# Hybrid RG-LRU and short-conv trunk on 8 cores: in the first group, GpSimd takes the cast and the square, ScalarE takes the conv's first tap, and the orders of the first stage are planned anew

## What was changed

It touches the RG-LRU of the first group alone (`g == 0`). GpSimd makes the bf16 cast of the conv output and the square of `a`, which were ScalarE's. ScalarE computes the conv's first tap from PSUM, with scale and bias by channel, which was VectorE's; VectorE adds the other three taps. GpSimd's weight transfers are now woven with its new work by an order of its own (`w` is a transfer; `a` to `d` are the casts and squares of tile and parity). The orders of PE, ACT and DVE, the slots of the weights (`FILLS`) and some places in the sequence of transfers (`FETCH_MOVES`) are set anew for the first stage.

```diff
--- before.py
+++ after.py
@@ -52,8 +52,8 @@
 
 
 PE_ORDER = (
-    "p6a6a1b6b0e7e4e2e6f4f3f7f2a3a4a0a7q1b0b1b2b6e7e5e3e3a2a3c4f0f7f2f3d7c1d0b4c2c3c6b5d1d2h3h4h0g1h7g4g3g0c2d3d5010700060407"
...
+    "p0a2a7b0b2e5e2e0e3f5f4q6f7f6a1a2a5a4c3b6b7c5b1b7c0a2a3c1e6e7f2e0e3f6f1f0d7d2c3b4d0b5g6d1g2h7h6g2g4c2h4h5d0d6050307010203"
...
@@ -73,8 +73,8 @@
...
 )
 ACT_ORDER = (
-    "pppppzpaaaaabaababbbaabqqqqbbbbfaeaaaabebbbbbaaabababbgfcdhddddccccccdc0c000c000d000d0000d00c00ddccdcc0d0d00hdgddcddcdcc"
...
+    "pppppzpiijjaqqaqqbbbbbaaiaaibekfkajjbabegaababbabaalbblakabbccfcddchddcckllddc0c000000000d00000000cddddccd00c00ddccghcdc"
...
@@ -85,26 +85,30 @@
...
 )
 DVE_ORDER = (
-    "pppppppzpazpaaaaaababbbbbbbfeeeaaeaaaqqaqaqabqbqbfbbqbebqbffcececdccdcdcddcdedeedeeffffcffgffdcdcdccdcgd0dgc0c0g0dggd000"
...
+    "pppzzpppppapaaaaabbbbbbqqqqqqqfqaaeaaaacccccbbbbbebfeefefeecfffdddddedeeeecfffffcgcdddccdcgdghd0000ggg0000h0000h00000000"
...
+)
+POOL_ORDER = (
+    "wwwawwwwwbwwwawwwabbwwwabcdwwwwcdcdwdwwcwwwwwwwwwwwwwwwwwwwwwwwwwwwwwwwwwwwwwwwwwwwwwwwwwwwwwwwwwwwwwwwwwwwwwwwwwwwwwwww"
...
 )
 FILLS = (
-    "0123456789abcd0135246798c135bad0264798c135abd0264798c135abd0264798c135abd0264798c135a2674089cd57408d3574081ba29dc3574601"
...
+    "0123456789abcd031542687ab035c9d1462087ab359cd1462087ab359cd1462087ab359cd1462087ab3594602178ad50217d350217bc948da3052617"
...
 )
 
-FETCH_MOVES = ((3, 1), (3, 2), (7, 6), (9, 8), (176, 174), (177, 176), (216, 215), (11, 10), (29, 28), (73, 71), (73, 72), (77, 76), (81, 78), (81, 79), (82, 80), (82, 81), (165, 164), (167, 166), (176, 175), (178, 177), (9, 8), (14, 12), (20, 19))
+FETCH_MOVES = ((3, 1), (3, 2), (7, 6), (9, 8), (176, 174), (177, 176), (216, 215), (11, 10), (29, 28), (73, 71), (73, 72), (77, 76), (81, 78), (81, 79), (82, 80), (82, 81), (165, 164), (167, 166), (176, 175), (178, 177), (9, 8), (14, 12), (20, 19), (8, 7), (10, 9), (12, 11), (15, 14), (16, 15), (22, 21), (23, 22), (24, 23), (25, 24))
 
 POST_FOLD = ((3, 0, 2, 2), (5, 0, 4, 2), (5, 0, 1, 1), (6, 0, 6, 1))
 
@@ -372,8 +376,8 @@
         post_sq, y_done, pre_sq, ln_done, rstd_done = map(per_tile, ("post_sq", "y_done", "pre_sq", "ln_done", "rstd_done"))
         silu_done, cg_done, tap2_done = map(per_tile, ("silu_done", "cg_done", "tap2_done"))
         early_sq, early_ln, early_rstd = map(per_tile, ("early_sq", "early_ln", "early_rstd"))
-        xcb_done, gelu_done, tanh_done, a_done, sqrt_step, mult_done = map(
-            per_rg, ("xcb_done", "gelu_done", "tanh_done", "a_done", "sqrt_step", "mult_done"))
+        tap_done, xcb_done, gelu_done, tanh_done, a_done, mult_step = map(
+            per_rg, ("tap_done", "xcb_done", "gelu_done", "tanh_done", "a_done", "mult_step"))
         lam_done = sem("lam_done")
 
         fold_done, y_scaled, x_done, hn_done, halo_done, act_done = map(
@@ -775,11 +779,12 @@
                     xc, _, rb, xc_was, _, rb_was = rg_place(g, n, blk)
                     XC, RR, IG, AA = (cell_f32(c, 2) for c in (xc, rb, rb + 4, rb + 8))
                     XCB = cell_bf(xc + 4, 2)
-                    act.wait_ge(conv_done[n][p], 2 * i + 2)
-                    if xc_was:
-                        act.wait_ge(gates_mm[xc_was[0]][xc_was[1]], 4 * xc_was[2] + 4)
-                    act.activation(out=XCB[:, :, 0:sz], in_=XC[:, :, 0:sz], func=AF.Copy).then_inc(xcb_done[n][p], 1)
-                    yield at
+                    if g:
+                        act.wait_ge(conv_done[n][p], 2 * i + 2)
+                        if xc_was:
+                            act.wait_ge(gates_mm[xc_was[0]][xc_was[1]], 4 * xc_was[2] + 4)
+                        act.activation(out=XCB[:, :, 0:sz], in_=XC[:, :, 0:sz], func=AF.Copy).then_inc(xcb_done[n][p], 1)
+                        yield at
                     act.wait_ge(hgb_done, 2)
                     if rb_was:
                         act.wait_ge(rgg_done[rb_was[0]][rb_was[1]], rb_was[2] + 1)
@@ -798,15 +803,32 @@
                                        bias=HC[:, c:c + 1]).then_inc(a_done[n][p], 1)
                         yield at
                     v = RR[:, :, 0:sz]
-                    act.wait_ge(a_done[n][p], 2 * i + 2)
-                    act.activation(out=v, in_=AA[:, :, 0:sz], func=AF.Square).then_inc(sqrt_step[n][p], 1)
+                    if g:
+                        act.wait_ge(a_done[n][p], 2 * i + 2)
+                        act.activation(out=v, in_=AA[:, :, 0:sz], func=AF.Square).then_inc(mult_step[n][p], 1)
+                        yield at
+                    act.wait_ge(mult_step[n][p], 3 * i + 1)
+                    act.activation(out=v, in_=v, func=AF.Ln, scale=-1.0, bias=1.0).then_inc(mult_step[n][p], 1)
                     yield at
-                    act.wait_ge(sqrt_step[n][p], 2 * i + 1)
-                    act.activation(out=v, in_=v, func=AF.Ln, scale=-1.0, bias=1.0).then_inc(sqrt_step[n][p], 1)
+                    act.wait_ge(mult_step[n][p], 3 * i + 2)
+                    act.activation(out=v, in_=v, func=AF.Exp, scale=0.5, bias=LNHALF).then_inc(mult_step[n][p], 1)
                     yield at
-                    act.wait_ge(sqrt_step[n][p], 2 * i + 2)
-                    act.activation(out=v, in_=v, func=AF.Exp, scale=0.5, bias=LNHALF).then_inc(mult_done[n][p], 1)
-                    yield at
+
+            def tap(n, p):
+                for i in range(2):
+                    sz, blk = size(0, n), 2 * i + p
+                    xc, _, _, xc_was, _, _ = rg_place(0, n, blk)
+                    XC = cell_f32(xc, 2)
+                    for j in range(2):
+                        c, v = 2 * blk + j, 2 * i + j + 1
+                        act.wait_ge(rows_in, 16)
+                        if xc_was:
+                            act.wait_ge(xcb_done[xc_was[0]][xc_was[1]], xc_was[2] + 1)
+                            act.wait_ge(in_step[xc_was[0]][xc_was[1]], 4 * xc_was[2] + 1)
+                        act.wait_ge(rgx_mm[n][p], v)
+                        act.activation(out=XC[:, j, 0:sz], in_=PS[:, banks.of["rgx", n, p, v], HALO:HALO + sz], func=AF.Identity,
+                                       scale=pcol(c, R_RGCW + 3), bias=pcol(c, R_RGCB)).then_inc(tap_done[n][p], 1)
+                        yield (0, n, p, j)
 
             def gelu(n, p):
                 for i in range(2 * NGRP):
@@ -833,7 +855,8 @@
 
             weave("act", ACT_ORDER, {"0": main(0), "1": main(1), "p": early(0), "q": early(1), "z": constants(),
                                      "a": rg(0, 0), "b": rg(0, 1), "c": rg(1, 0), "d": rg(1, 1),
-                                     "e": gelu(0, 0), "f": gelu(0, 1), "g": gelu(1, 0), "h": gelu(1, 1)})
+                                     "e": gelu(0, 0), "f": gelu(0, 1), "g": gelu(1, 0), "h": gelu(1, 1),
+                                     "i": tap(0, 0), "j": tap(0, 1), "k": tap(1, 0), "l": tap(1, 1)})
 
         @block.vector
         def _(e):
@@ -1033,7 +1056,7 @@
                     hot = at + ("u",) if g == 0 else at
                     xc, _, _, xc_was, _, _ = rg_place(g, n, blk)
                     XC = cell_f32(xc, 2)
-                    if xc_was:
+                    if xc_was and g:
                         dve.wait_ge(in_step[xc_was[0]][xc_was[1]], 4 * xc_was[2] + 1)
                         dve.wait_ge(xcb_done[xc_was[0]][xc_was[1]], xc_was[2] + 1)
                     for j in range(2):
@@ -1041,8 +1064,11 @@
                         b = banks.of["rgx", n, p, 2 * i + j + 1]
                         dve.wait_ge(rows_in, 16)
                         dve.wait_ge(rgx_mm[n][p], 2 * i + j + 1)
-                        step.up(dve.tensor_scalar(XC[:, j, 0:tp], PS[:, b, HALO:HALO + tp], pcol(c, R_RGCW + 3), pcol(c, R_RGCB), op0=ALU.mult, op1=ALU.add))
-                        yield hot
+                        if g:
+                            step.up(dve.tensor_scalar(XC[:, j, 0:tp], PS[:, b, HALO:HALO + tp], pcol(c, R_RGCW + 3), pcol(c, R_RGCB), op0=ALU.mult, op1=ALU.add))
+                            yield hot
+                        else:
+                            dve.wait_ge(tap_done[n][p], 2 * i + j + 1)
                         if ends:
                             out_count.up(dve.tensor_copy(OST[:, c, O_RGC_P:O_RGC_P + 3], PS[:, b, tp:tp + 3]))
                         for k in range(3):
@@ -1085,7 +1111,7 @@
                     dve.scalar_tensor_tensor(igv, igv, 1.0, XC[:, :, 0:sz], ALU.add, ALU.mult).then_inc(in_step[n][p], 1)
                     yield at
                     dve.wait_ge(in_step[n][p], 4 * i + 1)
-                    dve.wait_ge(mult_done[n][p], i + 1)
+                    dve.wait_ge(mult_step[n][p], 3 * i + 3)
                     dve.tensor_tensor(igv, igv, v, op=ALU.mult).then_inc(in_step[n][p], 1)
                     yield at
                     cs = slice(2 * blk, 2 * blk + 2)
@@ -1160,8 +1186,22 @@
                     pool.dma_start(out=WR[:, slots.of[key], :], in_=wts[key[1]]).then_inc(weights_in[slots.of[key]], 16)
```

(53 more changed lines are left out.)

## What the kernel has to compute

```python
D_MODEL, D_RNN, BLOCK_W, N_BLK, CONV_A, RG_C, D_FF = 1024, 1024, 256, 4, 4, 8.0, 2816

def _rglru_block(x, conv_buf, h0, w_in, conv_w, conv_b, ga_w, ga_b, gx_w, gx_b, lam, w_out):
    z = x @ w_in                                   # (B, T, 2*D_RNN)
    gate, xr = z[..., :D_RNN], z[..., D_RNN:]
    xc, new_buf = _causal_dwconv(conv_buf, xr, conv_w)      # 4 taps along the tokens
    xc = xc + conv_b
    hs, hT = _rglru(xc, h0, ga_w, ga_b, gx_w, gx_b, lam)
    y = (hs * jax.nn.gelu(gate)) @ w_out
    return y, new_buf, hT

def _rglru(xc, h0, ga_w, ga_b, gx_w, gx_b, lam):
    xb = xc.reshape(Bn, T, N_BLK, BLOCK_W)
    r = jax.nn.sigmoid(jnp.einsum('bthi,hij->bthj', xb, ga_w) + ga_b).reshape(Bn, T, D_RNN)
    ig = jax.nn.sigmoid(jnp.einsum('bthi,hij->bthj', xb, gx_w) + gx_b).reshape(Bn, T, D_RNN)
    log_a = -RG_C * r * jax.nn.softplus(-lam)
    a = jnp.exp(log_a)
    mult = jnp.sqrt(-jnp.expm1(2.0 * log_a))                  # sqrt(1 - a^2)
    u = mult * (ig * xc)
    # h = a_t * h + u_t along the tokens
```

## Baseline

| what | value |
|---|---|
| time, median of 3 runs | 1467.46 us (1467.4 to 1467.74) |
| the profiled execution: its own time | 1468.32 us |
| span of its slowest core | 1466.6 us (all cores 1462.5 to 1466.6) |
| PE matmul, busy | 1417.5 us, 97% of the span |
| DVE (VectorE), busy | 788.8 us, 54% |
| ACT (ScalarE), busy | 736.5 us, 50% |
| POOL (GpSimd), busy | 154.5 us, 11%, all of it weight transfers |
| chain that ended last, by engine | PE 81%, ACT 7%, DVE 6%, DMA 4% |
| granted TensorE clock in 30 to 40 us and in 80 to 100 us | 0.72 and 0.84 |

### One profiled run, no edit

How to read it: one execution, slowest core, us unless ns; L and a number is a source line. 1 busy time by engine, 2 the same in 40 slices (tenths; PEclk the granted TensorE clock), 3 DMA queues, 4 the chain that set the end, 5 groups by cost and what they waited for, 6 DMA issues and landing times.

```text
span 1466.6 us, 23858 instructions; the slowest of 8 cores (1462.5 to 1466.6 us)
## 1 busy us (share of the span) xinstructions
PE 1417.5 (97%) x9302; PEld 907.8 (62%) x9302; DVE 788.8 (54%) x1434; ACT 736.5 (50%) x1264; POOL 154.5 (11%) x296
## 2 busy tenths in 40 slices
PE   5889999999999999999999999999999999999996
PEld 2546666666666666666666666666666666666664
DVE  4996211768734587521287777664651138862204
ACT  4896212446753886512344678867541244452222
POOL 2010111101111011011101111010101110101100
PEclk9999999999999999999999999999999999999998
DMA  9966974849687369678574977566969655676812
GB/s 176 164 100 111 143 116 74 143 81 177 128 144 115 67 123 217 119 115 131 95 114 83 183 141 135 87 107 146 186 112 165 110 85 89 107 125 106 141 28 92
DMA packets 47345, 178.86 MB, mean 122 GB/s; under 512 B 5248, under 2 KB 5504, under 8 KB 46720
## 3 DMA queue, kind: packets, MB, share of 16 engines
q0 software_dynamic: 42048, 153.11, 64.1%
q1 hardware_dynamic: 5184, 24.22, 5.0%
HBM read 321.24 MB, written 9.17 MB: 225 GB/s over the span
## 4 chain that ended last, share of the span: by engine, by line
PE 81%; ACT 7%; DVE 6%; DMA 4%; issue 1%; SPq 0%; DVEq 0%; ACTq 0%; POOLq 0%
PE PS L146 81%; ACT AR L146 4%; DVE AR L146 2%; DMA WR<-wts 2%; ACT L146 1%; DVE Y L146 1%; DMA Y<-xin 1%; DVE X L146 1%; ACT SQ L146 1%; DVE HNT L146 1%; ACT Y L146 1%; DVE SQ L146 1%; DMA X<-xin 0%; DVE G L146 0%; ACT RSTD L146 0%
## 5 line engine op out<-in xcount | busy, mean ns | idle before, releaser
L146 PE MATMUL PS<-HNT,WR 128*128 128x354 bf16 (+4 forms) x6144 | 947.0, 315 | 11.7 <-DVE HNT L146 5.2
L146 PEld LDWEIGHTS PS<-HNT,WR 128*128 128x128 bf16 x6144 | 601.0, 98 | 344.2 <-issue 7.5
L146 PE MATMUL PS<-AR,WR 128*128 128x354 bf16 (+1 forms) x2304 | 360.3, 315 | 8.2 <-ACT AR L146 6.5
L146 DVE TENSOR_TENSOR AR<-SIL,PS 128x354 bf16<-128x354 f32 (+1 forms) x264 | 134.7, 522 | 394.8 <-PE PS L146 272.3
L146 PEld LDWEIGHTS PS<-AR,WR 128*128 128x128 bf16 x2304 | 225.1, 98 | 133.1 <-ACT AR L146 6.9
L146 ACT ACTIVATE SIL<-PS 128x354 f32<-128x354 f32 (+1 forms) x264 | 118.7, 465 | 333.8 <-PE PS L146 248.9
L156 POOL DMA_DIRECT2D WR<-wts x292 | 154.3, 531 | 1235.9 <-PE PS L146 1207.6
L146 ACT ACTIVATE SQ<-PS 128x354 bf16<-128x354 f32 (+1 forms) x192 | 90.1, 473 | 169.6 <-PE PS L146 157.2
L146 ACT ACT_TABLE_LOAD x107 | 137.3, 1283 | 23.0 <-PE PS L146 11.1
L146 DVE TENSOR_TENSOR SQ<-SQ 128x708 bf16<-128x708 bf16 (+3 forms) x184 | 83.3, 456 | 109.2 <-ACT SQ L146 105.8
L146 PE MATMUL PS<-G,WR 128*128 128x354 bf16 (+1 forms) x768 | 119.4, 313 | 2.2 <-DVE G L146 1.8
(11 more groups left out here) (46 smaller groups left out, 412.1 us busy)
## 6 DMA issues: line engine op xcount, KB each, us to landing
WR<-wts POOLq DMA_DIRECT2D x292, 512.0 KB, 8.4
yout<-X SPq DMA_DIRECT2D x10, 712.0 KB, 11.6
Y<-xin SPq DMA_DIRECT2D x8, 712.0 KB, 11.4
HNT<-xin SPq DMA_DIRECT2D x4, 1424.0 KB, 13.8
X<-xin SPq DMA_DIRECT2D x4, 356.0 KB, 5.7
X<-xin SPq DMA_DIRECT2D x2, 712.0 KB, 13.8
yout<-X SPq DMA_DIRECT2D x4, 356.0 KB, 2.3
ostout<-OST SPq DMA_DIRECT2D x1, 408.0 KB, 2.9
```

The costliest lines, as they stand in the source:

```text
L146: ins = make(*args, **kw)
```

## Measured

The edit hardly moved the run time (+0.16%).

| what | before | after |
|---|---|---|
| median time | 1467.76 us | 1470.34 us |
| ratio of the times, 95% interval | | 1.0016, 1.0009 to 1.0022 |
| the profiled execution: its own time | 1468.32 us | 1469.66 us |
| span of its slowest core; mean of the eight cores | 1466.6; 1464.5 us | 1468.0; 1466.8 us |
| ACT busy, DVE busy, POOL busy | 736.5, 788.8, 154.5 us | 737.8, 785.3, 175.3 us |

The change made the kernel slower by 0.16% of 1467.76, or 2.3 us.

What follows compares the result with a forecast made beforehand. In the first stage VectorE and ScalarE are nearly serial, so ScalarE's smaller saving sets the first-order gain: 3.4 + 1.5 - 1 = 3.9 us. Predicted 1463.6 us, range 1457 to 1470.

Steps and rivals of the forecast that it cites:

- ScalarE's relief: First RG-LRU stage: ScalarE loses casts (6.5 us) and squares (6.4 us), gains first taps (9.5 us); net 3.4 us less.
- VectorE's relief: First stage: VectorE loses 10.2 us; earlier conv and scans return 1 to 2 us of TensorE's time, counted as 1.5.
- GpSimd's slower links: Cast and square on GpSimd lengthen each block's chain by 1.6 us, hidden except in the first block; 1 us off.
- only the first stage can change: Behind 112 us TensorE is full and keeps its work, so only the stage from 18 to 112 us can give anything.
- The way to the slower side that was named: Weight fetches held behind GpSimd's casts or squares: TensorE waits 5 to 8 us, kernel about 1471 us; slower, chance 0.17.

## Afterwards

### Why the prediction was wrong

**The forecast.** 1463.6 us, 3.9 us faster, was the sum of ScalarE's relief (3.4 us), 1.5 us from VectorE's relief, and 1 us off for GpSimd's slower links. The kernel became 2.3 us slower, at 1470.34 us.

**Where it acts.** That only the first stage can change was nearly right: on the mean of the eight cores the changed kernel issues its 32nd weight transfer, at about 126 us, 1.9 us later than before, and its span is 2.3 us longer.

**The main cause: VectorE stands still while GpSimd computes.** The step that failed is the price of GpSimd's work: the prediction took off 1 us, for a longer chain of operations in each block, and nothing for what that work takes from another engine. The squares alone cost 3.2 us: with all eight cut from 708 columns to 4, and so left out nearly everywhere, the kernel went from 1.0016 of before to 0.9994. GpSimd's last two squares, 1.60 and 1.39 us, ran while VectorE wrote the eight normalized chunks of tile 0, which the next matmuls waited for. These eight took 7.17 us in place of 4.08, and TensorE stood for up to 2.16 us at a time. So a kernel that came to them 2.0 us earlier than before, on the mean of the cores, left them 1.1 us later. With those two squares made to wait until the eight were written, and nothing else in the program changed, the eight took 4.07 us and the kernel was as fast as before (ratio 1.0001, 0.9990 to 1.0012; the changed kernel 1.0016). With the two squares on ScalarE it was 1.0006, again with 4.07 us. I had priced GpSimd as an engine of its own; it also takes time from VectorE. The Trainium skill, SBUF — State Buffer, section "Who interferes with whom", says that a VectorE instruction with two SBUF inputs contends with a GpSimd instruction that reads SBUF, through a shared read interface. It calls the port pair that the two engines share an exclusive lock. The trace agrees: the normalized chunks read X and RSTD, both in SBUF, and the two that were held took 1.69 and 2.56 us where their fellows took 0.58. The second of them had begun, by its record, 0.8 us ahead of its square; why it was not done by then is not shown. The weight transfers that GpSimd issued between the squares were not the cause: with the squares cut to 4 columns and both transfers still there, the eight took 4.07 us.

**ScalarE's relief did not come.** The 3.4 us by which ScalarE was to be relieved, the largest term of the sum, left out the table loads. In 18 to 112 us it lost casts (6.3 us) and squares (18.7 - 12.1 = 6.6 us), gained taps (9.9 us against my 9.5), and loaded a table 14 times in place of 11, 3.9 us more, since the new order goes back and forth more often between kinds of functions. Sum: 0.9 us more work, not 3.4 less; its busy time in the stretch rose by 1.8 us. The loads can be read off ScalarE's timeline, but not by counting every change of function: an exp follows a tanh without a load at 34.9 us and with one at 55.2 us. That they cost the rest of the gain is argued, not shown: no run took them away. What a run did show is that with the eight squares cut to a few columns, and so GpSimd's squares nearly free, the kernel was at 0.9994 of before (0.9984 to 1.0003), so at most 2.3 us faster and not 3.9.

**VectorE's relief came in part.** It lost the sixteen taps, 10.2 us, but the sixteen operations that write the normalized input took 776 ns each in place of 581 and the scans 1004 ns in place of 944, so some 4 us came back as longer operations. Its busy time fell by 1.9 us in the stretch and by 3.5 us over the whole span. How much of the forecast 1.5 us it gave, no run shows by itself.

**The length of the links was no large miss.** By the link is meant the time from a block's operand to its cast or square, which was taken as 1.6 us for either. GpSimd took 0.78 us for a cast that ran alone and 1.38 us for a square; their means were 1.0 and 1.6 us, because some of them met VectorE. ScalarE waited only 0.2 us for GpSimd's results, TensorE 3.7 us for its casts.

**The way to the slower side that was named was the wrong one.** I put it on weight transfers that wait behind GpSimd's casts, with 5 to 8 us of TensorE's waits for weights and a time of 1471 us. The time came out near that by luck. Between 18 and 125 us TensorE waited 1.3 us for weights, and with eleven transfers issued ahead of the first cast, as in the kernel before, the kernel was 4.3 us slower than the changed one: tile 1's input then took 13.7 us to land and not 10.0, and ScalarE stood 3.36 us for it. By 50 us TensorE of core 2 had done 175 matmuls in the changed kernel, 151 in that run and 140 in the kernel before, so the held transfers are a large part of the early lead.

**What the move of the tap is worth.** With the tap back on VectorE, in the new orders, the kernel was 7.3 us slower (1.0066). These orders were planned with the tap on ScalarE, so this is its worth in them, and not what it gains over the kernel before.

**What stays open.** Whether fewer table loads would give the forecast gain; and the share of VectorE's new order, which puts three scans and a product between two of the first feed-forward products and makes ScalarE wait 3.38 us there. Neither was tried. Nor was the price of GpSimd's eight casts: four of them took 1.0 to 1.3 us in place of 0.78, and VectorE's scans beside them up to 1.46 us in place of 0.95.

### What to carry to other kernels

Before elementwise work goes to GpSimd, look at what VectorE does at those moments: operations of two SBUF inputs on VectorE lost 3.1 us here beside 3.0 us of GpSimd's, and if such an operation releases TensorE that time is lost to the kernel. Place GpSimd's work beside VectorE's PSUM reads, or make it wait; one semaphore wait was worth 2.2 us here. When work moves onto or off ScalarE, count the table loads of the new order before counting the work: three loads, 3.9 us, outweighed the 3.0 us that trading sixteen operations for sixteen others saved.

### What the runs showed of the hardware

- VectorE against GpSimd: eight operations of 128x354 with two SBUF inputs took 4.07 us without a GpSimd square beside them and 7.17 us with 2.99 us of squares. It works both ways: GpSimd's square took 1.38 us alone and up to 2.26 us beside VectorE, its cast 0.78 and up to 1.31 us. Which of the two is held does not follow from their recorded starts alone: at 38.49 us a square and a VectorE operation began together, and VectorE's took its usual 0.89 us and the square 2.11.
- One SBUF input can be enough: with the last two squares moved behind the eight, a copy of 128x2 on VectorE took 1.15 us beside a square, 0.17 without.
- GpSimd's issue of a weight transfer (0.53 to 0.59 us) beside the same VectorE operations left them at 0.58 us.
- VectorE operations that read PSUM and one SBUF tensor did not feel it: 583 ns on average with GpSimd at work in the stage, 581 ns without, and none took more than 0.59 us beside a square or a cast.
- Transfers in flight delay each other much, though the input and the weights are on different queues (q1 and q0): a 1.4 MB input in two halves landed after 10.0 us with three weight transfers issued ahead of it and after 13.7 us with eleven.
- A transfer plan that looks late can be early for what matters: here the input of tile 1 was worth more than the next weights, 4.3 us.
